# Padding ahead of the activation tiles of six stages, so that each has an offset of its own (modulo 512 bytes) from the weight ring

**Profiler page.** How to read it: one execution, slowest core, us unless ns; L and a number is a source line. 1 busy time by engine, 2 the same in 40 slices (tenths; PEclk the granted TensorE clock), 3 DMA queues, 4 the chain that set the end, 5 groups by cost and what they waited for, 6 DMA issues and landing times.

```text
span 1178.0 us, 21157 instructions
## 1 busy us (share of the span) xinstructions
PE 1133.4 (96%) x8998; PEld 1088.4 (92%) x8998; DVE 792.8 (67%) x1245; ACT 570.8 (48%) x994; POOL 157.1 (13%) x109
## 2 busy tenths in 40 slices
PE   7999999899999999997699999999999999999998
PEld 6889899899999999986699999999998779999998
DVE  4788556848988655999567666564757765766653
ACT  5557345535444455446455444444326655545432
POOL 3334201010000003865110000011000001000000
PEclk9999999999999998998699999998989999999999
DMA  9333334414554564222035553565422002655452
GB/s 360 139 129 120 132 143 163 160 71 169 196 209 158 172 214 172 73 72 75 33 108 211 183 200 128 196 240 213 146 103 107 2 1 108 215 187 196 130 193 84
DMA packets 27311, 174.10 MB, mean 148 GB/s; under 512 B 3024, under 2 KB 3536, under 8 KB 11088
## 3 DMA queue, kind: packets, MB, share of 16 engines
q1 hardware_dynamic: 26928, 168.55, 40.3%
q10 hardware_dynamic: 288, 4.19, 0.9%
HBM read 171.68 MB, written 1.05 MB: 147 GB/s over the span
## 4 chain that ended last, share of the span: by engine, by line
PE 80%; DVE 15%; ACT 2%; issue 1%; DMA 1%; SPq 0%; ACTq 0%; DVEq 0%
PE bank L480 79%; DVE conv L1434 5%; DVE low_ring L1087 3%; PE bank L899 1%; DMA w<-in_cmp_w 1%; DVE nsa_small L1604 1%; ACT high_ring L1894 1%; DVE mqk L1181 1%; DVE nsa_w L1630 0%; DVE u L1454 0%; ACT nsa_w L2167 0%; DVE kc L1228 0%; DVE conv L1437 0%; DVE norm_diag L1112 0%; DVE x L1422 0%
## 5 line engine op out<-in xcount | busy, mean ns | idle before, releaser
L1894 ACT ACTIVATE high_ring<-raw_ring 128x1024 fp32r<-128x1024 f32 (+2 forms) x346 | 318.8, 969 | 377.6 <-PE bank L480 373.6
L480 PE MATMUL bank<-h_hi,high_ring 128*128 128x256 f32 (+1 forms) x1584 | 448.5, 283 | 8.1 <-DVE h_lo L1107 8.1
L480 PE MATMUL bank<-h_lo,high_ring 128*128 128x256 f32 (+1 forms) x1584 | 444.4, 281 | 0.0
L480 PE MATMUL bank<-h_hi,low_ring 128*128 128x256 f32 (+1 forms) x1584 | 444.1, 280 | 0.0
L1087 DVE TENSOR_TENSOR low_ring<-raw_ring,high_ring 128x1024 fp32r<-128x1024 f32 (+3 forms) x319 | 352.6, 1144 | 118.5 <-ACT high_ring L1894 118.3
L480 PEld LDWEIGHTS bank<-h_hi,high_ring 128*128 128x128 f32 (+1 forms) x1584 | 302.3, 191 | 10.3 <-issue 7.1
L480 PEld LDWEIGHTS bank<-h_lo,high_ring 128*128 128x128 f32 (+1 forms) x1584 | 302.6, 191 | 0.5 <-issue 0.2
L480 PEld LDWEIGHTS bank<-h_hi,low_ring 128*128 128x128 f32 (+1 forms) x1584 | 302.6, 191 | 0.3
L480 PE MATMUL bank<-hidden_hi,high_ring 128*128 128x256 f32 x528 | 145.7, 276 | 0.0
L480 PE MATMUL bank<-hidden_lo,high_ring 128*128 128x256 f32 x528 | 145.7, 276 | 0.0
L480 PE MATMUL bank<-hidden_hi,low_ring 128*128 128x256 f32 x528 | 145.7, 276 | 0.0
(11 more groups left out here) (297 smaller groups left out, 1642.3 us busy)
## 6 DMA issues: line engine op xcount, KB each, us to landing
raw_ring<-in_ffn_in SPq DMA_DIRECT2D x44, 1024.0 KB, 4.8
raw_ring<-in_w_up SPq DMA_DIRECT2D x22, 1024.0 KB, 4.8
raw_ring<-in_ffn_out SPq DMA_DIRECT2D x32, 704.0 KB, 4.0
raw_ring<-in_w_in SPq DMA_DIRECT2D x11, 1024.0 KB, 8.0
raw_ring<-in_w_down SPq DMA_DIRECT2D x16, 704.0 KB, 4.1
raw_ring<-in_nsa_in SPq DMA_DIRECT2D x10, 1024.0 KB, 7.0
raw_ring<-in_wkv_x SPq DMA_DIRECT2D x8, 1024.0 KB, 4.8
raw_ring<-in_conv_in SPq DMA_DIRECT2D x8, 1024.0 KB, 4.9
```

The lines of the kernel that those rows point to most:

```text
L480: return pe.matmul(out, lhs, rhs, start=start, stop=stop, skip_group_check=True)
L1894: act.activation(hi[:, ks, :], raw[:, ks, :], ACT.Copy).then_inc(S["weights_hi"], 1)
```

**Starting point.**

| what | value |
|---|---|
| time, median of 3 runs (lowest to highest) | 1181.46 us (1178.45 to 1184.75) |
| profiled execution, its own time | 1179.83 us |
| span of the profile | 1178.0 us |
| TensorE matmul busy | 1133.4 us (96%), 8998 instructions |
| VectorE busy | 792.8 us (67%) |
| ScalarE busy | 570.8 us (48%) |
| GpSimd busy | 157.1 us (13%) |
| DMA queue of the weights | 168.55 MB, 40.3% of 16 engines |
| chain that ended last | PE 80%, DVE 15%, ACT 2% |
| mean granted TensorE clock | 0.973 |

**Reference program.**

```python
x = x + jnp.concatenate([attn_out, mlstm_out], axis=-1) @ w_out[l]
x = x + cross_attention(rmsnorm(x, norm_xattn_g[l]), rmsnorm(mem, norm_mem_g[l]),
                        wq_x[l], wkv_x[l], wo_x[l])
hf = rmsnorm(x, norm_ffn_g[l])
u = hf @ w_up[l]
g = causal_depthwise_conv(u[..., :D_FF], conv_ffn_w[l], conv_ffn_b[l])
x = x + (jax.nn.silu(g) * u[..., D_FF:]) @ w_down[l]
...
def swiglu_ffn(h, w_in, w_out):
    gate, up = jnp.split(h @ w_in, 2, axis=-1)
    return (jax.nn.silu(gate) * up) @ w_out
```

**Change tried.** Unused tiles are allocated ahead of operands: 224 bytes ahead of `xo`, 128, 256 and 320 bytes ahead of `hidden0`, `hidden1` and `hidden2`, 256 bytes ahead of `conv_act` and 96 bytes ahead of `nsa_o`. No instruction is added, removed or reordered. The operands then begin at 416 (`xo`), 320, 448 and 0 (`hidden0..2`), 384 (`conv_act`) and 288 (`nsa_o`) bytes past a multiple of 512 from the ring. What is allocated behind them in the same scope moves along. `h` and `cat` stay.

```diff
         xq = sb("xq", KT * T, F32, cross_scope)
+        sb("cross_offset", 56, F32, cross_scope)
         xo = Operand("xo", KT, cross_scope)
...
                 scope = ExitStack()
+                sb(f"offset{f}", (32, 64, 80)[f], F32, scope)
                 self.hidden = Operand(f"hidden{f}", FT, scope)
...
         convt = tiles(conv)
+        sb("conv_offset", 64, F32, conf_scope)
         conv_act = Operand("conv_act", KT, conf_scope)
...
         csrc = [nsa_buf("compress0", 3 * T), squares[:, 5 * T:8 * T]]
+        sb("nsa_offset", 24, F32, nsa_scope)
         o = Operand("nsa_o", KT, nsa_scope)
```

**Effect.** The kernel needs nearly the same time, 0.47% more.

| what | before | after |
|---|---|---|
| time, median of 20 runs (lowest to highest) | 1178.54 us (1174.25 to 1184.75) | 1183.99 us (1180.78 to 1190.33) |
| ratio of the times, 95% interval | | 1.0047 (1.0031 to 1.0063) |
| span of the profile | 1178.0 us | 1181.9 us |
| TensorE matmul busy | 1133.4 us | 1133.0 us |
| instructions | 21157 | 21157 |

The change made the kernel 5.45 us slower, just inside the half per cent that counted as no change.

The account below looks back on a forecast made before the run. The prediction took TensorE to bound the touched stages. To 1181.5 us it added 7.0 us, 3.5 each for hidden1 and hidden2, with hidden0 unchanged and small operands cancelling: 1188 us, range 1173 to 1203 us.

Parts of the forecast that it names:

- only the pace of matmuls could move: In the stages the change touches, TensorE has no idle time and instructions stay the same, so only matmul pace can change.
- the offset from the ring matters: Moving-tile reads collide with the next weights' load, by an amount depending on offset; 7 to 13 ns lost per matmul.
- nearness to the ring hurts: In the down projections, hidden1 (448) and hidden2 (0) lose 6.7 ns a matmul, 3.5 us each; hidden0 (320) keeps its pace.
- The sum forecast: Over the three down projections, hidden1 and hidden2 lose one step each, 2 x 3.5 = 7.0 us.
- the small operands cancel: xo, conv_act and nsa_o have 192 matmuls each; a step there is 1.3 us, and together they cancel.
- an offset of 0 or 448 might free the down projections: All three down projections fall to 106.7 ns, 10.6 us less, 1171 us; faster by over 0.5% had chance 0.22.
- The start of the sum: Whole kernel: 1181.5 us taken as the time before, plus 7.0 us, gives about 1188 us.
- The likeliest single verdict forecast: Whole kernel: slower by over 0.5%, chance 0.44.
- the no-change case: Whole kernel: time within 0.5% of before, chance 0.34.

**Why the prediction was right in its range and wrong in its map.**

The main cause of the 5.45 us is the pace of TensorE in two of the three down projections, whose matmuls stream tiles of the hidden operand. With that operand moved from 192 to 320 bytes past a multiple of 512 from the weight ring, down projection 0 went from 59.5 to 61.8 us; with it moved to 0, down projection 2 went from 59.5 to 63.0 us. With only these two moved the down projections ran at the same three paces and the kernel took 1187.17 us beside 1182.03 us, a ratio of 1.0051 (1.0018 to 1.0084) beside 1.0047 for the whole change. In the profile of that run a stretch of h, which no padding moves, was 4.4 us slower too, so it is the paces and not the ratio that single out the two operands.

- **That only the pace of matmuls could move: right.** The count of instructions, the busy share and the granted clock of 1.00 are the same, while the matmuls in a stretch of 40 us went from 355 to 336.
- **That the offset from the ring matters: right, with a limit.** When the three offsets were handed round among the down projections, the paces went with them (120.0 ns at 0, 117.8 at 320, 113.3 at 448). With 128 more bytes ahead of rings and operands alike the paces of the down projections stayed, so the distance counts. But an offset gives the set of possible paces, not always one. At 320 a few matmuls of one column put between the parts of the down projection switched it between 117.8 and 113.3 ns. At 192 both paces occur too. At 448 and at 0 three such disturbances each changed nothing. The prediction had seen that the offset is not all of it (two operands at 192 had different paces), but put no price on it.
- **That nearness to the ring hurts, by one step of 6.7 ns a matmul (3.5 us) each for hidden1 (448) and hidden2 (0) and by nothing for hidden0 (320): this is the step that failed.** hidden1, only 64 bytes short of a multiple of 512, lost nothing. hidden0, 192 bytes away from one as before but on the other side, lost 2.3 us. hidden2 lost 3.5 us as reckoned. The sum forecast was 7.0 us and the one measured in the trace 5.8 us, so it came out near by luck: the wrong charge for hidden1 stood in for the missing charge of hidden0.
- **That the small operands cancel: right.** xo went from 117.8 to 120.0 ns over 192 matmuls (0.4 us more), nsa_o from 117.8 to 116.7 (0.2 us less), conv_act stayed at 120.0. That is so in these two profiles; nsa_o left at 192 ran at 113.4 ns in three others.
- **That an offset of 0 or 448 might free the down projections down to 106.7 ns, 1171 us in all: not seen.** In none of the profiles did a down projection run below 113.3 ns. With all three at 0, all three ran at 120.0 ns, and the kernel took 1188.70 us beside 1182.63 us.
- **The start of the sum.** It took 1181.5 us, the median of three runs, as the time before; that of 20 runs is 1178.5 us. Of the 4 us between the forecast of 1188 and the measured 1184, 3 us come from there. The likeliest single verdict forecast was a slowdown of over 0.5%, and 0.47% fell just short of it; the no-change case had a chance of 0.34.

The Trainium skill ("TensorE: Matmul & The Clock Gate", in "Wait — 56ns, not 53.3ns?") gives the step of back-to-back matmuls at the higher clock as their columns over 2.4 GHz plus about 2.5 ns. An estimate from it for 256 columns is 109.2 ns. No down projection here had less than 113.3 ns; each of its matmuls has a weight load of its own, and no run here timed matmuls without one. The Trainium skill ("SBUF — State Buffer", in "Who interferes with whom") has the reads of the moving operand and of the weights as two independent ports of TensorE. That gives no reason for their distance to matter; the runs show that the distance changes the pace by up to 6.7 ns, and the measurement decides.

Why the distance matters stays open. The prediction read it as a collision of the moving tile's read with the load of the next weights, but no run took the weight loads away. A map of all offsets was not tried.

**What to carry to other kernels.**

In a stage that TensorE bounds, count matmuls per microsecond; the busy share is full at every pace. Where a small operand streams against weights from a ring, a pad of a few hundred bytes ahead of it can change each matmul by 4 to 7 ns at no cost in instructions. Here none of the pads made a down projection faster than it was at 192; 0 and 320 made it slower, 448 did not. At 448 only the good pace was seen, but the slower one was never met at entry there, so that it is safer than 192 is not shown. Judge an offset by the paces in several profiles, since the same addresses can show two.

**What the runs showed that was not expected.**

- TensorE's stream of weight loads and matmuls of 256 columns locks into one of a few exact rhythms (113.33, 117.78 or 120.00 ns a step) and keeps it for a hundred microseconds. The stream of h in the third feed-forward network ran at 113.3 ns in the kernel before and at 117.8 ns in three other profiles with h at the same distance, which is 984 x 4.45 ns = 4.4 us. The tile cat, which no run moved against the rings, ran at 117.8 ns in three of the eight profiles and at 113.4 in five.
- The rhythm can be passed on: in the kernel before with one-column matmuls put between the parts of its down projections, down projection 2 began at the 117.8 ns of the stage ahead of it, and one matmul of one column (two records in the trace) set it to 113.3. The times of the kernel before range from 1174.25 to 1184.75 us; that such switches make up part of that range is likely but was only argued.
- With the hidden operand at 320, the stream entered the down projection at 113.3 ns and fell to 117.8 in each of the five profiles that had it there undisturbed at entry. At 192 and the same pace at entry it stayed at 113.3 in all six down projections that had it there.
